# A mixture-of-experts encoder layer on one core: another order of work in the last expert turn

### Which function is being tuned?

```python
for e in range(N_EXPERTS):                       # 16
    a = jax.nn.silu(hf @ w_gate[e]) * (hf @ w_up[e])     # 1024 -> 512
    y = y + gates[:, e:e + 1] * (a @ w_down[e])          # 512 -> 1024
```

### What does the change do?

The last turn gets another order on three engines, and the last scatter other waits. TensorE: gate; the whole of down nb - 2 (its parts are now j = 4 to 7 of the turn); up (now j = 8 to 11); three clock-keeping matmuls; the transposes of the last activations; eight clock-keeping matmuls; the last product, part by part, both banks within each part. ScalarE and VectorE: the splits of down nb - 2 ahead of those of up; the last activations ahead of all four parts of the last weights. The output of nb - 2 is emptied ahead of `last_hi`. Bank 0 of the last product is emptied by ScalarE, bank 1 by VectorE. GpSimd's last scatter waits for both of these (`s_last`) and for the landing of nb - 2's scatter. The functions `gate_up` and `down` get arguments for this, with defaults that leave the other turns as they are. The loads (SyncE) are not edited.

```diff
@@ GpSimd
             scatter(nb - 2, 0)
-            scatter(nb - 1, 1)
+            pool.wait_ge(s_last, 2)
+            pool.wait_ge(s_sc[0], nb * 8)
+            pool.sem_inc(waited_pool, 1)
+            pool.indirect_dma_start(out[0], bass.IndirectOffsetOnAxis(ap=meta_i[:, 1, 0:1], axis=0), eo[1][:], None,
+                                    bounds_check=T - 1, oob_is_err=False, compute_op=ALU.add).then_inc(s_sc[1], 16)
@@ ScalarE
             actT_hi(nb - 2)
-            hi_parts(nb - 1, 1, 4, 9)
+            act.wait_ge(w_ld[2], nb * 8)
+            for j in range(4):
+                hi_part(nb - 1, 2, j, 4 + j)
+            act.wait_ge(w_ld[4], nb * 8)
+            hi_part(nb - 1, 4, 0, 8)
             silu(nb - 1)
-            hi_parts(nb - 1, 1, 9, PIECES)
+            for j in range(1, 4):
+                hi_part(nb - 1, 4, j, 8 + j)
+            out_evac(nb - 2, 0, count(nb - 1, 7))
+            actT_hi(nb - 1, last_hi)
             act.wait_ge(w_ld[5], nb * 8)
-            for j in range(3):
+            for j in range(4):
                 hi_part(nb, 5, j, j)
-            actT_hi(nb - 1, last_hi)
-            hi_part(nb, 5, 3, 3)
-            out_evac(nb - 2, 0, count(nb - 1, 11))
             act.wait_ge(s_meta, nb)
-            for half in range(2):
-                act.wait_ge(s_half, half + 1)
-                ins = act.activation(eo[1][:, half * 512:(half + 1) * 512], banks[half][:], ACT.Copy, scale=meta_g[:, 1, :])
-            ins.then_inc(s_oa, 1)
+            act.wait_ge(s_half, 1)
+            act.activation(eo[1][:, 0:512], banks[0][:], ACT.Copy, scale=meta_g[:, 1, :]).then_inc(s_last, 1)
@@ VectorE
-            lo_parts(nb - 1, 1, 4, PIECES)
-            act_mul(nb - 1)
-            for j in range(3):
+            for j in range(4):
+                lo_part(nb - 1, 2, j, 4 + j)
+            for j in range(4):
+                lo_part(nb - 1, 4, j, 8 + j)
+            act_mul(nb - 1, 11)
+            actT_lo(nb - 1, last_hi, last_lo)
+            for j in range(4):
                 lo_part(nb, 5, j, j)
-            actT_lo(nb - 1, last_hi, last_lo)
-            lo_part(nb, 5, 3, 3)
+            dve.wait_ge(s_meta, nb)
+            dve.wait_ge(s_half, 2)
+            dve.tensor_scalar(eo[1][:, 512:D], banks[1][:], meta_g[:, 1, :], None, ALU.mult).then_inc(s_last, 1)
@@ TensorE
-            gate_up(nb - 1, 1)
-            down(nb - 2, 0, nb - 1, (0, 1))
+            gate_up(nb - 1, 1, (0,))
+            down(nb - 2, 0, nb - 1, 4)
+            gate_up(nb - 1, 1, (1,), 4)
+            pe.wait_ge(s_oa, nb - 1)
+            keep_clock(banks[6][:], 3)
             acts_T(nb - 1)
-            down(nb - 2, 0, nb - 1, (2, 3))
+            keep_clock(banks[6][:], 8)
             pe.wait_ge(s_alo, nb)
-            for half in range(2):
-                for k in range(4):
-                    pe.wait_ge(s_elo, count(nb, k))
-                    tile_ = slice(k * P, (k + 1) * P)
+            for k in range(4):
+                pe.wait_ge(s_elo, count(nb, k))
+                tile_ = slice(k * P, (k + 1) * P)
+                for half in range(2):
...
-                ins.then_inc(s_half, 1)
+                    if k == 3:
+                        ins.then_inc(s_half, 1)
```

More of the change, by code:

```diff
@@ L398, in build @@
         s_half = sem("last_half_filled")
+        s_last = sem("last_out_evac")
         waited_pool, waited_sp = sem("waited_pool"), sem("waited_sp")
@@ L1868, in rows_lo, with act_mul @@
                 ins.then_inc(s_rlo, 1)
-            def act_mul(b):
+            def act_mul(b, last=7):
                 dve.wait_ge(s_silu, b + 1)
-                dve.wait_ge(s_used, count(b, 7))
+                dve.wait_ge(s_used, count(b, last))
                 if not isinstance(b, int) or b >= 1:
@@ L2380, in three, with gate_up @@
                 return pe.matmul(dst, act_lo, w_hi_, start=False, stop=last)
-            def gate_up(b, q):
+            def gate_up(b, q, kinds=(0, 1), at_=0):
                 first, second = (isinstance(b, int) and b == n for n in range(2))
@@ L2392, in gate_up @@
                     pe.wait_ge(s_mul, b)
-                for j in range(8):
+                for j in range(4 * kinds[0], 4 * kinds[-1] + 4):
                     if first and j == 4:
@@ L2398, in gate_up @@
                     kind, part = j // 4, j % 4
-                    pe.wait_ge(s_elo, count(b, j))
+                    pe.wait_ge(s_elo, count(b, j + at_))
                     if isinstance(b, int) and b == 0 and j == 2:
@@ L2405, in gate_up @@
                         lo_ = slice(k * 512, (k + 1) * 512)
-                        ins = three(banks[2 + kind][:], rows_hi_[:, tile_], rows_lo_[:, tile_], e_hi[buffer(b, j)][:, cols_],
+                        ins = three(banks[2 + kind][:], rows_hi_[:, tile_], rows_lo_[:, tile_], e_hi[buffer(b, j + at_)][:, cols_],
                                     e_lo[3 * q + kind][:, lo_], k == 0, k == KT - 1)
@@ L2416, in acts_T, with down @@
                 ins.then_inc(s_at, 1)
-            def down(b, q, turn_, parts=range(4)):
+            def down(b, q, turn_, at_=8):
                 pe.wait_ge(s_alo, b + 1)
@@ L2422, in down @@
                     pe.wait_ge(s_oa, b)
-                for k in parts:
-                    pe.wait_ge(s_elo, count(turn_, 8 + k))
+                for k in range(4):
+                    pe.wait_ge(s_elo, count(turn_, at_ + k))
                     tile_ = slice(k * P, (k + 1) * P)
@@ L2428, in down @@
                         lo_ = slice(k * D + half * 512, k * D + (half + 1) * 512)
-                        ins = three(banks[5 + half][:], gaT_hi[:, tile_], gaT_lo[:, tile_], e_hi[buffer(turn_, 8 + k)][:, cols_],
+                        ins = three(banks[5 + half][:], gaT_hi[:, tile_], gaT_lo[:, tile_], e_hi[buffer(turn_, at_ + k)][:, cols_],
                                     e_lo[3 * q + 2][:, lo_], k == 0, k == 3)
```

### What did one profiled run look like?

How to read it: one execution, slowest core, us unless ns; L and a number is a source line. 1 busy time by engine, 2 the same in 40 slices (tenths; PEclk the granted TensorE clock), 3 DMA queues, 4 the chain that set the end, 5 groups by cost and what they waited for, 6 DMA issues and landing times.

```text
span 791.7 us, 10886 instructions
## 1 busy us (share of the span) xinstructions
PE 747.9 (94%) x3680; PEld 607.8 (77%) x3680; DVE 603.7 (76%) x930; ACT 461.6 (58%) x689; POOL 78.0 (10%) x94
## 2 busy tenths in 40 slices
PE   5899999999999898889999999999999999999994
PEld 3664858788898787678787787888888888888882
DVE  5767482997799877835548568899899999999882
ACT  5952333131233988621559333787888888887782
POOL 0000000000000000000000001122222232222111
PEclk9999999999999999999999998999999999999997
DMA  8830203020120200022130675999999999999741
GB/s 291 298 107 1 84 23 106 27 80 1 38 96 27 78 31 1 2 62 97 54 116 18 246 294 182 420 364 385 379 372 383 373 391 372 369 369 383 306 159 21
DMA packets 28542, 146.53 MB, mean 185 GB/s; under 512 B 4791, under 2 KB 6711, under 8 KB 21976
## 3 DMA queue, kind: packets, MB, share of 16 engines
q1 hardware_dynamic: 23320, 135.53, 45.3%
q0 software_dynamic: 5184, 10.50, 5.0%
HBM read 141.81 MB, written 12.58 MB: 195 GB/s over the span
## 4 chain that ended last, share of the span: by engine, by line
PE 72%; DVE 15%; ACT 6%; DMA 4%; issue 3%; SPq 0%; POOL 0%; DVEq 0%; ACTq 0%; POOLq 0%
PE bank L1992 17%; PE bank L2378 11%; PE bank L2380 10%; PE bank L2379 10%; PE bank L1930 9%; PE bank L1937 3%; DMA slot<-in_w_down 2%; PE bank L2373 2%; PE bank L2004 1%; ACT w_hi L727 1%; PE bank L2292 1%; PE bank L2290 1%; PE bank L2291 1%; DVE w_lo L1165 1%; PE bank L2415 1%
## 5 line engine op out<-in xcount | busy, mean ns | idle before, releaser
L1849 DVE TENSOR_TENSOR e_lo<-slot,e_hi 128x1024 fp32r<-128x1024 f32 x192 | 221.4, 1218 | 9.4 <-ACT e_hi L1045 9.3
L1045 ACT ACTIVATE e_hi<-slot 128x1024 fp32r<-128x1024 f32 x192 | 188.2, 1061 | 7.7 <-DMA slot<-in_w_down 4.9
L1165 DVE TENSOR_TENSOR w_lo<-w_raw,w_hi 128x1024 fp32r<-128x1024 f32 x41 | 49.4, 1222 | 69.8 <-ACT w_hi L727 69.6
L727 ACT ACTIVATE w_hi<-w_raw 128x1024 fp32r<-128x1024 f32 x41 | 42.7, 1057 | 96.9 <-DMA w_raw<-in_w_in 63.2
L2378 PE MATMUL bank<-e_hi,hgT_hi 128*128 128x512 f32 x240 | 95.0, 396 | 0.3 <-DVE hgT_lo L1861 0.3
L2380 PE MATMUL bank<-e_hi,hgT_lo 128*128 128x512 f32 x240 | 93.6, 390 | 0.0
L2379 PE MATMUL bank<-e_lo,hgT_hi 128*128 128x512 f32 x240 | 93.4, 389 | 0.0
L2378 PEld LDWEIGHTS bank<-e_hi,hgT_hi 128*128 128x128 f32 x240 | 45.2, 189 | 9.5 <-DVE hgT_lo L1861 0.7
L2380 PEld LDWEIGHTS bank<-e_hi,hgT_lo 128*128 128x128 f32 x240 | 45.1, 188 | 9.6
L2379 PEld LDWEIGHTS bank<-e_lo,hgT_hi 128*128 128x128 f32 x240 | 45.1, 188 | 8.9
L2378 PE MATMUL bank<-e_hi,gaT_hi 128*128 128x512 f32 x120 | 48.1, 401 | 0.0
(11 more groups left out here) (395 smaller groups left out, 1671.6 us busy)
## 6 DMA issues: line engine op xcount, KB each, us to landing
slot<-in_w_down SPq DMA_DIRECT2D x16, 2048.0 KB, 16.6
slot<-in_w_gate SPq DMA_DIRECT2D x16, 2048.0 KB, 14.6
slot<-in_w_up SPq DMA_DIRECT2D x16, 2048.0 KB, 16.0
w_raw<-in_w_in SPq DMA_DIRECT2D x18, 512.0 KB, 3.5
w_raw<-in_w_out SPq DMA_DIRECT2D x8, 512.0 KB, 3.7
w_raw<-in_w_k_mem SPq DMA_DIRECT2D x4, 512.0 KB, 6.1
x_in<-in_x SPq DMA_DIRECT2D x4, 512.0 KB, 9.2
w_raw<-in_w_v_mem SPq DMA_DIRECT2D x4, 512.0 KB, 6.0
```

What stands on the lines that cost most here:

```text
L727: act.activation(w_hi[ring(m)][:], w_raw[ring(m)][:], ACT.Copy).then_inc(s_wh, 1)
L1045: act.activation(e_hi[buffer(b, j)][:], slot[slot_][:, 1024 * part:1024 * (part + 1)], ACT.Copy).then_inc(s_ehi, 1)
L1165: dve.tensor_tensor(w_lo[slot_][:], w_raw[slot_][:], w_hi[slot_][:].bitcast(F32), ALU.subtract)\
L1849: dve.tensor_tensor(e_lo[slot_][:, at_], slot[slot_][:, at_], e_hi[buffer(b, j)][:].bitcast(F32), ALU.subtract)\
```

### How fast was the old version?

| what | value |
|---|---|
| time, median of 3 runs | 795.36 us (794.49 to 795.76) |
| span of the profiled execution | 791.7 us, 10886 instructions |
| own time of the profiled execution | only the span is recorded; the median of the runs stands 3.7 us above it |
| mean granted clock of TensorE over the span | 0.987 of full |
| PE, DVE, ACT, POOL busy | 747.9, 603.7, 461.6, 78.0 us |
| expert turns in the loop | one every 17.75 us (down loads issued at 684.27, 702.02, 719.77) |
| last turn | from 755.27 on |

### Faster or slower?

Run time went up by 0.74%.

The changed kernel takes 801.29 us (median of 5 runs, 798.65 to 803.17) against 795.36: 1.0074 of the time before, 95% interval 1.005 to 1.0099, so 4.0 to 7.9 us slower. Run again on another occasion it was 1.0077 (1.0049 to 1.0105). The forecast was 800.7 us.

A forecast was written before the change was run, and what follows sets the result against it. TensorE was 72% of the chain, its end set by the last weights' load. Stall +4.0, its clock +1.6, old stall's clock -1.6, lost cover +1.3 gave 5.3 us on 795.36: 800.7 us, range 798.8 to 802.8.

The forecast's parts named there:

- The stall: Between gate and down nb - 2: TensorE idle 4.0 us because ScalarE waits for weights landing at 762.36.
- Its clock: Behind the stall, the lower TensorE clock costs 1.6 us over one product; bounds 0 and 3.2.
- Rival 1: The clock holds through the 4.0 us stall on TensorE, giving 799.1 us; chance 0.12.
- The way from up to the last product: From up's last matmul start to the last product's start, every link uncovered: 4.85 us, 777.0 to 781.9.
- the split order: ScalarE splitting the last activations ahead of the last weights puts 1.2 us on the path.
- Rival 5: Last weights ready together with last_lo despite the split order: 1.2 us less, 799.5; chance 0.02.
- The last product: On TensorE, 24 matmuls at full clock, 5.3 us from first to last start, ending at 787.2.
- rival 2: The lower clock also catches the last product, behind transposes and a break: 802.3 us; chance 0.10.
- The tail: After the last matmul, bank 1's emptying by VectorE takes 0.68 us; the tail stays the same, no gain.
- The sum: Last bank full 5.3 us later, span 791.7 to 797.0, median 795.36 to 800.7 us, 0.7% slower.
- Rivals 3 and 4: Down nb - 2's weights land early: no stall, 795.0, chance 0.06; landing varies toward early, about 798.3, chance 0.06.
- the new wait for M's scatter: On GpSimd, nb - 2's scatter lands by 780.1 or so, so the last scatter's wait is long met.

The follow-up runs named there:

- a0_again: The changed kernel run again unedited, against the kernel before: 803.28 us, ratio 1.0077.
- a1_loads: The changed kernel with the weights of down nb - 2 loaded ahead of the last turn's up weights: 794.52 us, 0.9996 of the kernel before.
- b1_loads: The kernel before, old order of products, with the weights of down nb - 2 loaded ahead of the last turn's up weights: 799.83 us, ratio 1.0053.
- a5_fill: The changed kernel with 15 more clock-keeping matmuls between gate and down nb - 2: 799.34 us, 1.0054 of the kernel before.
- a4_nokeep: The changed kernel without its 11 clock-keeping matmuls: 803.72 us, 1.0112 of the kernel before.
- a2_weights: The changed kernel with the last weights split ahead of the last activations and of emptying nb - 2's banks: 800.32 us, 1.0061 of the kernel before.
- b2_tail: The kernel before with only the change's tail (part-by-part last product, bank 1 emptied by VectorE, last scatter's new waits): 795.31 us, ratio 0.9996.
- b3_acts: The kernel before with the change's tail and the last activations split ahead of the last weights, other order kept: 794.41 us, ratio 0.9996.
- c1_three: The changed kernel with loads swapped, three parts of down nb - 2 before up and one after, mixed last splits, four clock-keeping matmuls: 793.93 us, 0.9972 of the kernel before.

### Why the prediction held, point by point

**The stall** was forecast with 4.0 us, from start to start, and measured so it is 4.80 (4.24 in a0_again; the idle times of the rows are 4.63 and 4.08). The mechanism is shown by a1_loads, where it goes with the order of loads, and by b1_loads, where it moves to up. The size was off through the landing: I took 6.9 us behind T0 from the one profile before, and it was 7.9 in that of the change and 7.4 in a0_again. The Trainium skill's DMA: Bandwidth & Descriptors (Rules for kernel authors) has a kernel issue its loads early and wait late; a1_loads agrees, with 6.1 us given back when the load is moved with the wait, and so does b1_loads, where moving the load alone made a wait of 5.26 us.

**Its clock**, 1.6 us, was 1.5 (6.94 less 5.44) in the profile and 1.7 in a0_again (7.16 less 5.44), and 1.3 to 1.5 by a5_fill. Rival 1, a clock that holds, did not occur in the profiles; a4_nokeep came near the upper bound of 3.2 that I gave, with 2.9 (8.35 less 5.44).

**The way from up to the last product**: forecast 4.85 us, measured 4.86 (780.12 to 784.98), link by link 0.48, 0.74, 0.78, 0.50, 1.08 and 1.28. The last product was released by the low half of its first weight part, as forecast, and a2_weights shows the 1.2 us of the split order as 1.3. Rival 5 falls with that.

**The last product** ran at full clock with 5.35 us between first and last start (5.3 forecast), so rival 2 did not occur; without the clock-keeping matmuls the lower clock did catch it (6.96 us in a4_nokeep). **The tail** was forecast as no cost and cost 0.2 us at most, by b2_tail. VectorE's emptying took 0.75 us, not the 0.68 taken from ga, inside the bounds of 0.6 to 0.9, and started 0.51 us behind the last matmul's start where I took 0.43.

**The sum**: from T0 to the last matmul I forecast 31.9 us (787.2 - 755.27) and it was 32.7. The difference is the landing. The median came within 0.6 us of the forecast (801.29 and 800.7), which is in part luck: its interval is 2 us wide to either side, and the rerun's median was 803.28. The terms are what the profiles bear out.

**Rivals 3 and 4**, the weights landing earlier: in all eight profiles of the old order of loads the landing in the profile before, 6.9 us behind T0, is the earliest; in the other seven it was 7.4 to 7.9. The single profile was no middle value, and the spread that rival 4 had put toward early lies toward late.

What the prediction had right only in part, besides the landing, is GpSimd. It said that the new wait for M's scatter is long met, which is true for the change (777.26 and 792.54 are 15.3 us apart), but it did not read from the rows before that the two scatters stood only 7.86 us apart, where M's landing asks for about 7. That missing floor is what my expectation for b1_loads lacked.

### What carries over to other kernels?

Before products are reordered, look when each operand lands, not only when it is split: an engine that splits in program order turns an early request into a stall of everything behind it, and the order of the loads has to move with the order of the products. An operand that is ready should not be queued behind one that isn't, in either direction: weights that landed long ago go ahead of activations without cover, activations go first where other products cover the way. And look for the next floor before you count a gain: here two accumulating scatters stand about 7 us apart, one waiting for the other, and in b3_acts that took back 2.1 of the 3.2 us that TensorE had won.

### What did the runs show of the hardware beyond that?

- The two scatters, one waiting for the other, were 7.04, 6.88 and 7.05 us apart in b1_loads, b3_acts and c1_three: 6.0 to 6.2 us from the first one's start to its landing, its own issue of 1.6 us included, and 0.85 us until the next started.
- Behind a stall of nearly the same length (4.63 and 4.55 us) the clock was back to 1.00 after 3 us of matmuls in one execution and after over 5 in another.
- The part ahead of the experts ended anywhere from 494.1 to 498.8 us in the profiled executions, in code that no edit touched; a spread of 4.7 us, nearly the whole effect of the change. The four latest starts (497.85 to 498.79) are in the profiles with the lowest granted clock over the span, 0.976 to 0.979; the other eight have 0.984 to 0.988. The time follows the clock in the same way: of 29 executions of the kernel before in one set, the four with a granted clock of 0.977 took 797.6 to 799.0 us, the four with 0.989 or 0.990 took 793.4 to 793.7. No run here sets the clock of that part, so that it is the cause is likely and not shown, and why it differs stays open. The two medians of the changed kernel (801.29 and 803.28) differ by 2.0 us; that is why the distances inside the last turn carry the argument.
